# A long transformer kernel on one core: the order of the second attention's four head pairs, and of the weight splits around it

**Trace summary.** The page is one execution under the profiler, slowest core; times in us unless marked ns, Lnnn a source line. Parts: engine busy times, 40 slices in busy tenths (PEclk is TensorE's granted clock), DMA queues, the critical chain, the costliest instruction groups (busy, mean ns, idle before and its releaser), DMA issues.

```text
span 1646.1 us, 35624 instructions
## 1 busy us (share of the span) xinstructions
PE 1524.5 (93%) x14631; PEld 1450.3 (88%) x14631; DVE 1101.5 (67%) x1628; ACT 830.1 (50%) x1436; POOL 325.7 (20%) x349
## 2 busy tenths in 40 slices
PE   7778999999999968987987999999999997799998
PEld 7775999999999957876767999999999995599998
DVE  6966677757766486975566766556665578577753
ACT  5567644555444348743444444454444444664542
POOL 0604211122111142443201111111111141021100
PEclk9989999999999989999997999999999998899999
DMA  7540455564555533330003555545555531155553
GB/s 249 175 148 1 142 192 182 186 197 154 180 171 184 172 103 112 120 103 4 4 4 102 170 177 169 191 154 182 174 171 181 174 129 64 37 182 188 183 184 124
DMA packets 67697, 235.33 MB, mean 143 GB/s; under 512 B 8272, under 2 KB 11472, under 8 KB 67536
## 3 DMA queue, kind: packets, MB, share of 16 engines
q1 hardware_dynamic: 66096, 231.31, 42.9%
q10 hardware_dynamic: 1440, 1.76, 0.4%
HBM read 230.94 MB, written 1.05 MB: 141 GB/s over the span
## 4 chain that ended last, share of the span: by engine, by line
PE 78%; DVE 12%; issue 5%; ACT 2%; POOL 1%; DMA 0%; DVEq 0%; POOLq 0%; ACTq 0%
PE ps L499 77%; DVE w_lo L1909 2%; PE ps L507 1%; DVE cacc L2035 1%; DVE rs L2439 1%; DVE xraw L2283 1%; PE ps L896 1%; POOL sq L2839 0%; DVE scr L2642 0%; DVE ZZ L2407 0%; ACT w_hi L1288 0%; POOL sR L2829 0%; DVE hn L2271 0%; DVE sR L2138 0%; DVE sR L2143 0%
## 5 line engine op out<-in xcount | busy, mean ns | idle before, releaser
L1909 DVE TENSOR_TENSOR w_lo<-w_raw,w_hi 128x1024 fp32r<-128x1024 f32 x434 | 603.0, 1393 | 79.2 <-ACT w_hi L1288 79.1
L1288 ACT ACTIVATE w_hi<-w_raw 128x1024 fp32r<-128x1024 f32 x434 | 455.9, 1052 | 191.5 <-PE ps L499 181.6
L499 PE MATMUL ps<-x_hi,w_hi 128*128 128x272 f32 (+1 forms) x1800 | 520.8, 289 | 11.9 <-DVE w_lo L1909 11.8
L499 PE MATMUL ps<-x_hi,w_lo 128*128 128x272 f32 (+1 forms) x1800 | 517.2, 287 | 0.0
L499 PE MATMUL ps<-x_lo,w_hi 128*128 128x272 f32 (+1 forms) x1800 | 516.1, 287 | 0.0
L499 PEld LDWEIGHTS ps<-x_hi,w_hi 128*128 128x128 f32 x1800 | 342.0, 190 | 16.8 <-DVE w_lo L1909 12.4
L499 PEld LDWEIGHTS ps<-x_hi,w_lo 128*128 128x128 f32 x1800 | 342.1, 190 | 0.0
L499 PEld LDWEIGHTS ps<-x_lo,w_hi 128*128 128x128 f32 x1800 | 341.6, 190 | 0.3
L499 PE MATMUL ps<-f_prod_hi,w_lo 128*128 128x272 f32 (+1 forms) x880 | 251.0, 285 | 0.0
L499 PE MATMUL ps<-f_prod_hi,w_hi 128*128 128x272 f32 (+1 forms) x880 | 250.7, 285 | 0.0
L499 PE MATMUL ps<-f_prod_lo,w_hi 128*128 128x272 f32 (+1 forms) x880 | 250.2, 284 | 0.0
(11 more groups left out here) (390 smaller groups left out, 2239.8 us busy)
## 6 DMA issues: line engine op xcount, KB each, us to landing
w_raw<-w_dram SPq DMA_DIRECT2D x434, 512.0 KB, 3.4
h<-x_dram SPq DMA_DIRECT2D x4, 256.0 KB, 5.9
out_dram<-h SPq DMA_DIRECT2D x1, 1024.0 KB, 4.7
cs<-consts_dram SPq DMA_DIRECT2D x1, 704.0 KB, 7.6
cs<-consts_dram ACTq DMA_DIRECT2D x1, 552.5 KB, 3.3
cs<-consts_dram SPq DMA_DIRECT2D x1, 436.0 KB, 9.5
cs<-consts_dram SPq DMA_DIRECT2D x1, 400.0 KB, 3.1
Xc<-kcT ACTq DMA_DIRECT2D x2, 128.0 KB, 5.1
```

The costliest lines, as they stand in the source:

```text
L499: return pe.matmul(o, lhsT, rhs, start=start, stop=stop)
L1288: act.activation(hi_at(n), raw_at(n), ACT.Copy).then_inc(s_hi, 1)
L1909: dve.tensor_tensor(lo_at(n), raw_at(n), hi_at(n).bitcast(F32), ALU.subtract).then_inc(s_lo, 1)
```

**Old kernel.**

| what | value |
|---|---|
| median of three runs | 1650.17 us |
| the profiled execution: its time, its span | 1648.09 us, 1646.1 us |
| TensorE matmul busy | 1524.5 us (93%) |
| VectorE busy | 1101.5 us (67%) |
| ScalarE busy | 830.1 us (50%) |
| granted TensorE clock, mean | 0.971 of full speed |
| 1360 to 1370 us: TensorE, VectorE busy; granted clock | 9.43, 9.76 us; 1.00 |
| 1370 to 1380 us: the same | 4.31, 9.79 us; 0.66 |
| 1380 to 1390 us | 4.25, 7.02 us; 0.84 |
| 1390 to 1400 us | 9.77, 9.09 us; 0.81 |
| 1400 to 1410 us | 3.81, 6.87 us; 0.70 |
| 1410 to 1420 us | 5.63, 6.59 us; 0.84 |
| 1420 to 1430 us | 10.00, 2.82 us; 0.95 |
| 1430 to 1440 us | 10.00, 7.30 us; 1.00 |
| bytes moved in 1380 to 1430 us | 0 to 2 GB/s |
| exponentials of pair 3 on ScalarE | 1416.33 to 1419.53 us |
| copies of pair 2's transposed weights on ScalarE, six | 1419.54 to 1423.21 us |

**Task.**

```python
rel = jax.nn.relu(jnp.einsum("bqhd,bkd->bqhk", qib, ki))
score = jnp.einsum("bqh,bqhk->bqk", wib, rel)            # index score, 8 heads
score = jnp.where(causal[None], score, -jnp.inf)
_, idx = lax.top_k(score, topk)
...
logits = jnp.einsum("bqgrd,bqkgd->bqgrk", qg, kg) * scale
logits = jnp.where(valid[:, :, None, None, :], logits, -jnp.inf)
p = jax.nn.softmax(logits, axis=-1)
o = jnp.einsum("bqgrk,bqkgd->bqgrd", p, vg)
...
return out @ w_o          # then the last feed-forward block
```

**Modification.** Four things are reordered; no instruction is added or removed. TensorE makes the scores of pair 3 right after those of pair 2, and transposes the weights of pairs 2 and 3 together, ahead of both outputs. ScalarE makes the exponentials of pair 3 before it copies the output of pair 1, copies the transposed weights of pairs 2 and 3 together, and rounds the first half of the projection's input later. VectorE makes no low part of a chunk beyond the last one that the query projections use, until all sums of the attention are done; then it makes two, and both halves of `rest2` follow. The first two ranks of query block 1 move from the middle of the query projections to behind them.

```diff
--- before.py
+++ after.py
@@ -1262,12 +1262,12 @@
             scores2(1)
             outputs2(0)
             scores2(2)
+            scores2(3)
             weights2(1)
             outputs2(1)
-            scores2(3)
             weights2(2)
+            weights2(3)
             outputs2(2)
-            weights2(3)
             outputs2(3)
             for n in range(KT):
                 dense(("ao", n), X2, T1, KT, "at_w_o_p", n * P, P, (s_xl, 56) if n == 0 else None, xo=NM)
@@ -1881,12 +1881,12 @@
             outputs2(0)
             exps2(2)
             weights2(1)
+            exps2(3)
             outputs2(1)
+            weights2(2)
+            weights2(3)
+            outputs2(2)
             rounded2(1, 0)
-            exps2(3)
-            weights2(2)
-            outputs2(2)
-            weights2(3)
             outputs2(3)
             rounded2(3, 4)
             step = normed(6, X3, ("norm_g_2", 1, 2), hx, T1, done["bv", 3])
@@ -2724,7 +2724,7 @@
             for z in range(4):
                 index(z)
             for n in range(2, 10):
-                ahead(("qk", n))
+                lower(min(last_chunk["qk", n] + 2, last_chunk["qk", 9]))
                 if n == 9:
                     scores2(0)
                 if n > 2:
@@ -2739,11 +2739,10 @@
                 if n == 7:
                     query_inverse(0)
                     choose(2)
-                if n == 8:
-                    rank(1, 0)
-                    rank(1, 1)
+            rank(1, 0)
             turned(14)
             query_factor(1)
+            rank(1, 1)
             query_inverse(1)
 
 
@@ -2758,8 +2757,9 @@
             sums2(1)
             scores2(3)
             sums2(2)
+            sums2(3)
+            lower(last_chunk["qk", 9] + 2)
             rest2(0)
-            sums2(3)
             rest2(4)
             out_proj("ao", hx, T1, normed(X3, ("norm_g_2", 1, 2), hx, T1))
             feed_forward(4, hx, T1, lambda: norm_factor(6, 0, T1), 0.5, lambda k: None)
```

**After the run.** Run time went down by 0.71%.

The changed kernel takes 1637.43 us (median of four runs, 1635.10 to 1638.98), against 1648.65 us for the kernel before in the same measurement (four runs, 1645.46 to 1652.73). The ratio, taken over all runs, is 0.9929, with a 95% interval of 0.9908 to 0.9949: 11.7 us less, between 8.4 and 15.2 (the two medians alone differ by 11.2). The prediction counted from 1650.17 us, the median of three runs of the kernel before; with a fourth run it is 1648.65.

A forecast was written before the change was run, and what follows sets the result against it. No engine was taken as the limit by itself: TensorE waits in turn for VectorE and ScalarE. Removing two waits gives together 6.5 to 9 us, likeliest 8, so 1642 us, between 1637.5 and 1647.5 with 8 chances in 10.

The forecast's parts named there:

- First term: Query projections: pair 0's masking starts some 3.6 us earlier, shrinking TensorE's gap; with the next projection and ranks, 3.3 to 4.7 us.
- Second term: Attention's tail: pair 3 is masked without VectorE's 5.49 us idle, and the output projection begins 3 to 4.5 us earlier.
- The term's first half: Tail, ScalarE: copies of transposed weights begin at about 1416.3 us instead of 1419.5.
- The second half: Tail, from those copies on: ScalarE copies without a break, and the output projection begins 3 to 4.5 us earlier than 1429.59.
- The way to a slower time: Output projection: held-back chunk loads and the lower clock meet it, losing all 8 us and some 4 more: 1654 us.

The follow-up runs named there:

- the tail alone: The kernel before with only the attention's new orders on TensorE, ScalarE and VectorE, query projections as before: ratio 0.9966, 5.6 us less.
- the front alone: The kernel before with only the query projections' part (two splits postponed, two ranks moved behind), attention in its old order: ratio 0.9982, 3.0 us less.

**Why the prediction had the mechanism right and the tail's gain too small.**

**The main cause.** The kernel is faster because in the second attention's tail TensorE, from pair 1's transposes on, no longer waits for VectorE and ScalarE in turn, and because pair 0's masking is no longer queued behind work that nobody needs yet. The whole change took the kernel from 1648.65 to 1637.43 us (ratio 0.9929, 0.9908 to 0.9949), and 10.9 us less in a second measurement. The tail's new order alone took off 5.6 us (3.0 to 8.2), the part in the query projections alone 3.0 us (0.5 to 5.6). Call front the stretch from the last operation of pair 0's mask to the masking of pair 2's scores, and tail the one from there to the first matmul of the output projection. In the two traces of the whole change the tail is shorter by 5.5 us on average (24.9 us against 30.4 in the two traces of the kernel before), the front by 4.7 us (23.9 against 28.6): 10.1 us of the 11.7. From the output projection on, nothing changed (216.5 us in every trace of either), so each microsecond won there reached the end.

**First term, right: 3.3 to 4.7 us by the earlier masking of pair 0.** Between three traces with the new front and five with the old it measured 4.1 to 5.2 us, 4.5 on average (above 4.7 only against the one trace in which the clock stayed up). The masking starts 0.54 us after the mask, and not 4.18, which is the 3.6 us that were read off the two splits and two ranks in front of it. How those 3.6 us divide between splits and ranks is read from the trace alone and was not tried separately. The prediction gave the next projection up to 1.4 us more if the clock did not fall, and that condition held as a condition, though it was worth more. In one of three traces of that part the clock stayed at its upper level (2.4 GHz) over the projection that follows, and from pair 0's last scores to the end of that projection it took 3.6 us; in the other two, with the same gap of 2.6 us ahead, it fell to 0.66 in the next stretch, and they took 5.1 us, against 5.6 and 5.8 us in the two traces of the kernel before. The front as a whole was 0.9 us shorter in the one trace than in the others (23.51 us against 24.37 and 24.39). The Trainium skill ("TensorE: Matmul & The Clock Gate", in "What's actually happening") says that the place of the change of level varies with the phase at the kernel's start. By that rule, equal gaps may end at either level, and these three traces agree; that the phase is the reason they do not show.

**Second term, mis-sized, the step that failed: "The output projection begins 3 to 4.5 us earlier".** It measured 6.5 us in the second trace of the whole change and 6.6 us with the tail alone, and 4.25 us only where the clock was low. The term's first half was right: ScalarE was to copy pair 2's transposed weights from 1416.3 us instead of 1419.5, which is 17.0 us after the masking of pair 2 instead of 20.2, and the copies began 16.4, 16.7 and 17.3 us after it in the three traces with the new tail. The second half failed. From the first of these copies to the projection it took 10.05 us before, and the prediction's own numbers leave 8.8 to 10.3 us; it measured 7.3 us with the tail alone and 7.1 us in the second trace of the whole change (8.65 us in the first, at the lower clock). The prediction ended the stretch by ScalarE's copying "without a break" and priced at next to nothing what TensorE gains there. With the tail alone that was 2.7 us. Pair 3's transposes (1.85 us) no longer stand between the two outputs, the outputs of both pairs run without a break in 4.9 us where they took 5.3 in two lots, and they begin 2.45 us after the first copy, not 2.87, beside the rest of the copying. ScalarE makes ten copies in 4.87 us, where the old order needed 5.7 us for the same ten, in two lots. With that the chain of waits never returns to ScalarE: from the start of pair 1's transposes it lies on TensorE alone. It takes 14.75 us there with the tail alone (granted clock 0.71 in 1405 to 1410 us, then 1.00), and 17.06 us in the first trace of the whole change, where the lower level lasted through pair 1's transposes and outputs. The 5.07 us that VectorE had in the old chain, to mask pair 3 ahead of dividing pair 2's weights, are gone altogether, and so are the 1.4 us of pair 3's scores, which now fall into a wait. Two other numbers of the term were right: the masking of pair 3, forecast for 1407.8 us, begins 8.4 us after that of pair 2, which is 1407.8 counted from 1399.35, and the price of 1.2 us by which pair 1's transposes wait for PSUM banks (8.93 us after pair 2's masking instead of 7.68).

**What the old waits did not tell.** The largest wait in the tail was VectorE's 5.5 us ahead of pair 3's masking. With only pair 3's scores moved ahead the wait was gone and the time the same (ratio 1.0004, 0.9988 to 1.0019). With pair 3's exponentials moved too the runs gave 4.3 us (2.1 to 6.6), and the tail was 1.8 us shorter in the one trace. The joined transposes and the later rounding took another 4.7 us off it in the trace of the tail alone, but by the timed runs only 1.3 us (5.6 against 4.3), inside the scatter; so that they help is seen in the traces, and how much stays open. TensorE's new order of the scores is worth something only together with ScalarE's.

**The way to a slower time did not come about.** Feared was that the low parts held back would also hold back two chunk loads, and that these and the lower clock would meet the output projection. They did hold back loads. Before, 105 to 108 GB/s were moved from 1370 to 1380 us; in the first trace of the whole change, at most 3 GB/s were moved from 1370 to 1410 us, and 210 GB/s in 1410 to 1415. The loads came before the projection began at 1416.58 us, the clock was at 1.00 there, and from there the kernel took as long as before.

**The sum and the chances.** Forecast were 1642 us, 8 us less than 1650.17; measured were 1637.43. Of the 4.6 us between them 1.5 lie in the starting figure (1648.65 us with a fourth run of the kernel before). Some 2.1 lie in the two stretches, where the two terms measured 4.65 and 5.5 us, 10.1 together and not 8, and most of that in the second. The last 1.0 us is in neither and within the scatter of the runs. So the time fell outside the range partly by that starting figure, which says nothing of the mechanism. Half a per cent was 8.25 us: a sum of 8 us put the odds at even, one of 10.1 us would have put them well over it.

**What stays open.** The two parts alone gave 3.0 and 5.6 us by the timed runs, 8.6 us together, the whole 11.7 and 10.9. The intervals overlap, and no interaction was shown; that the parts help each other a little by keeping TensorE busier is possible and was not settled. The kernel with pair 3's scores and exponentials ahead was faster in its runs (ratio 0.9974, at least 2.1 us less) than its one trace shows (1.7 us from the mask to the projection). That trace is of a run of 1646.51 us, where its ten reach from 1641.46 to 1647.54, so scatter can cover it.

**What to carry to other kernels.**

Read from the chain which engine each stage returns to, and ask of a new order whether the chain would still go back there. A long wait can hide another behind it: taking away VectorE's 5.5 us was worth nothing as long as ScalarE's order kept TensorE waiting in its place. When the new order keeps one engine supplied throughout, price the stage by that engine's own work at both clock levels, and not by the engine that was the pace before. For a change of a few microseconds in a long kernel, measure from the last event that the change leaves alone: the time up to it scattered here by 5.4 us, as much as each half of the effect.

**What the runs showed of the hardware.**

- The same untouched 1370 us of program took 1367.1 to 1372.5 us in eight traces. The differences come in steps at stretches with gaps on TensorE: between the first traces of before and after, 1.6 us of the difference appear by 143 us (the granted clock in 130 to 140 us was 0.83 before and 1.00 after), 1.5 us near 640 us and 1.5 us from 783 to 811 us, and 0.8 us is given back by 886 us. In 1200 to 1340 us, where TensorE was busy throughout and the clock 1.00, there is no step. So TensorE has gaps well outside this attention too (it was busy 3.2 of 10 us in 870 to 880 us of the kernel before), which the description of the kernel before puts too simply.
- In the changed kernel the gap of 2.6 us ahead of the last query projection was followed by the upper level in one trace (3.6 us up to its end) and mostly by the lower in the other (5.1 us), and with the front alone, behind the same gap, by the lower too (5.1 us).
- ScalarE's copies of 512 columns out of PSUM last 0.60 us each, but ten in a row took 4.87 us, 0.49 us apiece; copies that wait singly for TensorE's transposes at the lower clock came every 0.85 us.
